# A decoder block on eight cores: x read in gathered parts up to a core's own tokens, and token blocks dealt first with last

## The edit

Part 0 of x comes as before. Parts 1 to 3 are no longer one direct transfer of SyncE, but three indirect ones (128 rows of 4 KB each) that GpSimd issues, ahead of its clearing of `mod[:, 2:6]`. Their row numbers come with the small input `cg`, are turned by the transposition that turns c, and copied into `x_idx` by VectorE. Where a part holds only tokens behind the core's own, its row numbers lie out of bounds and its rows are skipped: all three parts for token blocks 0 and 1, two for blocks 2 and 3, one for blocks 4 and 5, none for 6 and 7. VectorE clears parts 1 to 3 of `xa` first, so skipped ones are zero. Cores 0 to 7 now hold token blocks 0, 7, 1, 6, 2, 5, 3, 4.

```diff
--- before.py
+++ after.py
@@ -13,6 +13,8 @@
 P = 128
 SEQ, D = 512, 1024
 TOK = SEQ // CORES
+
+BLOCK_OF = (0, 7, 1, 6, 2, 5, 3, 4)
 ND = D // P
 HALF = 512
 POOL_G = 4
@@ -53,7 +55,7 @@
 A_LAST = N_A - 2 * KH
 
 STREAM = [("A", i) for i in range(A_ROWS)] + [("W", 0), ("W", 1)]
-X_AFTER = (("A", 0), ("A", 3))
+X_AFTER = ("A", 0)
 LAT_AFTER = (("A", 3), ("A", 5))
 TABLES_AFTER = ("A", A_ROWS - 1)
 STREAM += [("A", i) for i in range(A_ROWS, A_ROWS + 4)] + [("W", i) for i in range(W_GATE, W_GATE + 4)]
@@ -72,6 +74,7 @@
 GAIN_BANK = (7, None, 5, 1)
 Q_AT = 192
 NB = 8
+CGR = 2 * ND + KCH - 1
 
 
 
@@ -89,7 +92,7 @@
 NWD = 4
 
 
-def build(nc, xa_in, cg_in, b_ada, wstream, lat_w, tab_in, k_upT, row_in, keys, expert_uv, out):
+def build(nc, x_first, x_rest, cg_in, b_ada, wstream, lat_w, tab_in, k_upT, row_in, keys, expert_uv, out):
     base = (nc.sbuf_base + 31) // 32 * 32
     ctx = ExitStack()
     with ctx:
@@ -143,7 +146,8 @@
         rtmp = at("rtmp", 96.5, [P, 2, KCH, 2, ROPE // 2])
         sqk = at("sqk", 97.5, [P, KV_LORA])
         rxw = at("rxw", 99, [P, WIN])
-        cg_rows = at("cg_rows", 99.5, [2 * ND, P])
+        cg_rows = at("cg_rows", 99.5, [CGR, P])
+        x_idx = at("x_idx", 100, [P, KCH - 1], U32)
         csm = at("csm", 100.5, [P, 3, ND])
         mcol = at("mcol", 100.59375, [P, 2, ND])
         nmax = at("nmax", 100.71875, [P, PAIRS])
...
@@ -333,10 +339,8 @@
                     sp.wait_ge(s_ada if k0 == "A" else s_wused, b0 + 1)
                 sp.dma_start(ring[:, j % RING, :, :], wstream[j, :, 0:BLOCK].rearrange("p (k n) -> p k n", k=4)
                              ).then_inc(s_ring[j % RING], 16)
-                if (kind, b) in X_AFTER:
-                    i = X_AFTER.index((kind, b))
-                    c = (slice(0, 1), slice(1, KCH))[i]
-                    sp.dma_start(xa[:, c, :, :], xa_in[:, c, :, :]).then_inc(s_x[i], 16)
+                if (kind, b) == X_AFTER:
+                    sp.dma_start(xa[:, 0, :, :], x_first).then_inc(s_x[0], 16)
                 if (kind, b) in LAT_AFTER:
                     i = LAT_AFTER.index((kind, b))
                     k = slice(4 * i, 4 * i + 4)
@@ -360,6 +364,12 @@
             pool.wait_ge(s_ones, 1)
             nc.gpsimd.affine_select(out=ident, in_=ones[:], pattern=[[-1, P]], compare_op=ALU.is_equal, fill=0.0, base=0,
                                     channel_multiplier=1).then_inc(s_ident, 1)
+            pool.wait_ge(s_xidx, 1)
+            pool.wait_ge(s_zero_x, 1)
+            for c in range(1, KCH):
+                index = bass.IndirectOffsetOnAxis(ap=x_idx[:, c - 1:c], axis=0)
+                nc.gpsimd.indirect_dma_start(xa[:, c, :, :].rearrange("p k n -> p (k n)"), None, x_rest, index,
+                                             bounds_check=(KCH - 1) * P - 1, oob_is_err=False).then_inc(s_x[1], 16)
             nc.gpsimd.memset(mod[:, 2:6, :], 0.0).then_inc(s_zero_r, 1)
             nc.gpsimd.memset(eps[:], EPS).then_inc(s_eps, 1)
             pool.wait_ge(s_ident, 1)
@@ -424,7 +434,7 @@
             act.wait_ge(s_var, 1)
             a.activation(rxw[:], rxw[:], ACT.Sqrt).then_inc(s_std, 1)
 
-            act.wait_ge(s_x[1], 16)
+            act.wait_ge(s_x[1], 16 * (KCH - 1))
             for kh in range(KH):
                 for k in range(4 * kh, 4 * kh + 4):
                     a.activation(sqx[:, k, :].rearrange("p (c n) -> p c n", c=KCH), xa[:, :, k, :], ACT.Square
@@ -613,7 +623,9 @@
                 last.then_inc(s_mod, 1)
 
             v.memset(mod[:, 0:2, :], 0.0).then_inc(s_zero_c, 1)
+            v.memset(xa[:, 1:KCH, :, :], 0.0).then_inc(s_zero_x, 1)
             dve.wait_ge(s_ctr, 1)
+            v.tensor_copy(x_idx[:], bank[7][:, 2 * ND:CGR]).then_inc(s_xidx, 1)
             v.tensor_copy(csm[:, 0:2, :], bank[7][:, 0:2 * ND].rearrange("p (i k) -> p i k", i=2)).then_inc(s_csm, 1)
             dve.wait_ge(s_sig_c, 1)
             link(v.tensor_tensor(csm[:, 2, :], csm[:, 0, :], csm[:, 2, :], ALU.mult))
@@ -855,7 +867,7 @@
 
             pe.wait_ge(s_ident, 1)
             pe.wait_ge(s_c, 16)
-            nc.tensor.transpose(bank[7][:, 0:2 * ND], cg_rows[:], keep[0:2 * ND, 0:2 * ND]).then_inc(s_ctr, 1)
+            nc.tensor.transpose(bank[7][:, 0:CGR], cg_rows[:], keep[0:CGR, 0:CGR]).then_inc(s_ctr, 1)
             pe.wait_ge(s_x[0], 16)
             for k in range(ND):
                 e, j = divmod(k, 4)
@@ -1182,7 +1194,6 @@
     x = a["x"][0]
     k12 = np.concatenate([a["sub_keys1"][0], a["sub_keys2"][0]], axis=0)
     shared = {
-        "cg": np.concatenate([a["c"][0].reshape(ND, P), a["g_pre1"][0].reshape(ND, P)]),
         "b_ada": a["b_ada"][0].reshape(6, D),
         "wstream": stream(), "lat_w": lat_w,
         "k_upT": kvu[..., :NOPE].transpose(2, 1, 0),
@@ -1197,11 +1208,16 @@
     }
 
     def own(core):
-        first = core * TOK
+        first = BLOCK_OF[core] * TOK
         mine = slice(first, first + TOK)
         window = np.arange(first - PAST, first + TOK) if first else np.concatenate([TOK + np.arange(PAST), np.arange(TOK)])
         order = np.concatenate([window, np.setdiff1d(np.arange(SEQ), window)])
         pos = first + np.arange(P) % TOK
+        keys_of = x[order].reshape(KCH, P, ND, P).transpose(3, 0, 2, 1)
+
+        used = -(-max(first + TOK - P, 0) // P)
+        places = np.arange((KCH - 1) * P).reshape(KCH - 1, P)
+        places[used:] = (KCH - 1) * P
         mixed = {
             **tables, "rope_k": np.stack([t[order].reshape(KCH, P, ROPE // 2).transpose(1, 0, 2) for t in (cos, sin)], 1),
             "band": np.pad(band(first), ((0, P - WIN), (0, 0), (0, 0))),
@@ -1209,7 +1225,8 @@
             "place": pos[:, None].astype(f),
         }
         return {
-            "xa": x[order].reshape(KCH, P, ND, P).transpose(3, 0, 2, 1),
+            "x_first": keys_of[:, 0], "x_rest": keys_of[:, 1:].transpose(1, 0, 2, 3).reshape((KCH - 1) * P, ND * P),
+            "cg": np.concatenate([a["c"][0].reshape(ND, P), a["g_pre1"][0].reshape(ND, P), places.astype(f)]),
             "row": np.concatenate([order.astype(f)[None, :], a["g_post1"], a["g_pre2"], a["g_post2"]], 1),
             "tab": np.concatenate([mixed[name].reshape(P, -1) for name in TAB], 1),
         }
@@ -1219,7 +1236,7 @@
     for core in range(CORES):
         mine = {k: np.ascontiguousarray(v) for k, v in own(core).items()}
         in_maps.append({f"in_{k}": v for k, v in {**shared, **mine}.items()})
-    names = ("xa", "cg", "b_ada", "wstream", "lat_w", "tab", "k_upT", "row", "keys", "expert_uv")
+    names = ("x_first", "x_rest", "cg", "b_ada", "wstream", "lat_w", "tab", "k_upT", "row", "keys", "expert_uv")
     nc = bacc.Bacc("TRN2", target_bir_lowering=False, num_devices=1)
     args = []
     for name in names:
@@ -1228,5 +1245,5 @@
     args.append(nc.dram_tensor("out_0", (P, HALF), F32, kind="ExternalOutput").ap())
     build(nc, *args)
     r = run_bass_kernel_spmd(nc, in_maps, core_ids=list(range(CORES)))
-    rows = np.stack([r.results[core]["out_0"].reshape(2, TOK, HALF) for core in range(CORES)])
+    rows = np.stack([r.results[BLOCK_OF.index(b)]["out_0"].reshape(2, TOK, HALF) for b in range(CORES)])
     return rows.transpose(0, 2, 1, 3).reshape(1, SEQ, D)
```

More of the change, by code:

```diff
@@ L224, in build @@
         s_wr = sem("q_up_rope_doubled")
+        s_xidx = sem("x_places_ready")
+        s_zero_x = sem("x_cleared")
         s_xwn = sem("window_scaled")
```

## The program it belongs to

```python
def rmsnorm(x, gain):
    y = x * rsqrt(mean(x * x, -1) + 1e-6)
    return y * gain

mod = silu(c) @ w_ada + b_ada                  # (1024) @ (1024, 6*1024)
xn = rmsnorm(h, g_pre1) * (1 + scale1) + shift1
proj = xn @ w_in                               # pool channels | q latent | kv latent | rope key | gates
y_pool = multiscale_pool(x_pool, ...) @ w_pool_o   # looks at most 15 tokens back
y_mla = latent_attention(q_lat, kv_lat, k_rope, ...) @ w_mla_o   # causal over all earlier tokens
h = h + gate1 * rmsnorm((sigmoid(gate_a) * y_pool + sigmoid(gate_b) * y_mla) @ w_out, g_post1)
xn2 = rmsnorm(h, g_pre2) * (1 + scale2) + shift2
# peer: 8 heads, top 16 of 128*128 experts for each token; rows of expert_u and expert_v are gathered
y2 = peer(xn2, w_query, sub_keys1, sub_keys2, expert_u, expert_v)
h = h + gate2 * rmsnorm(y2, g_post2)
```

## Baseline

| | before |
|---|---|
| median of three runs | 394.26 us |
| the profiled execution: its own time | 392.27 us |
| its span on the slowest core (core 0) | 390.5 us |
| spans of cores 0 to 7 | 390.5, 390.0, 387.1, 390.4, 389.9, 385.7, 387.1, 386.3 us |
| busy share of the span: PE, DVE, ACT, POOL | 62%, 57%, 27%, 23% |
| transfers of core 0 | 126.77 MB, mean 325 GB/s |
| of it the gathers' queue (q0) and SyncE's (q1) | 67.11 MB, 59.30 MB |
| chain that ended last, by engine | DMA 43%, PE 25%, DVE 17%, issue 6%, ACT 5% |

### One profiled run, no edit

The page is one execution under the profiler, slowest core; times in us unless marked ns, Lnnn a source line. Parts: engine busy times, 40 slices in busy tenths (PEclk is TensorE's granted clock), DMA queues, the critical chain, the costliest instruction groups (busy, mean ns, idle before and its releaser), DMA issues.

```text
span 390.5 us, 3090 instructions; the slowest of 8 cores (385.7 to 390.5 us)
## 1 busy us (share of the span) xinstructions
PE 241.7 (62%) x957; PEld 94.2 (24%) x957; DVE 224.5 (57%) x467; ACT 105.7 (27%) x292; POOL 90.2 (23%) x93
## 2 busy tenths in 40 slices
PE   0639789998858503787428556565562656666564
PEld 0638766343212100354002001010000111000001
DVE  3679739982912095262498777984349733434333
ACT  2241221242002010042306222072220732222224
POOL 4038020000000000005414633236221273223100
PEclk9999699699999865699655865657555585555556
DMA  7999999999999999998999999999999999999991
GB/s 245 336 300 343 294 366 332 338 346 345 356 331 344 345 342 346 324 318 264 309 341 342 343 339 348 336 352 339 305 341 342 341 345 345 350 337 336 293 344 43
DMA packets 17846, 126.77 MB, mean 325 GB/s; under 512 B 2003, under 2 KB 2275, under 8 KB 2979
## 3 DMA queue, kind: packets, MB, share of 16 engines
q0 software_dynamic: 9360, 67.11, 50.5%
q1 hardware_dynamic: 8290, 59.30, 45.1%
q10 hardware_dynamic: 180, 0.16, 0.1%
HBM read 126.31 MB, written 0.26 MB: 324 GB/s over the span
## 4 chain that ended last, share of the span: by engine, by line
DMA 43%; PE 25%; DVE 17%; issue 6%; ACT 5%; POOL 2%; SPq 1%; DVEq 0%; POOLq 0%
DMA raw<-in_expert_uv,eidx 31%; PE bank L849 22%; DMA ring<-in_wstream 12%; DVE mod L585 6%; DVE raw L826 3%; PE bank L899 2%; POOL raw L398 2%; ACT wd L550 1%; SPq L334 1%; ACT wg L546 1%; ACT L542 1%; ACT L528 1%; DVE cand L794 1%; DVE cand L797 1%; ACT junk L488 1%
## 5 line engine op out<-in xcount | busy, mean ns | idle before, releaser
L849 PE MATMUL bank<-raw,wd 128*64 128x512 f32 x256 | 111.5, 991 | 85.8 <-ACT wd L550 85.8
L826 DVE SCALAR_TENSOR_TENSOR raw<-raw,xn2d 128x1024 f32<-128x1024 f32 x64 | 77.7, 1224 | 84.2 <-DMA raw<-in_expert_uv,eidx 84.1
L398 POOL DMA_INDIRECT raw<-in_expert_uv,eidx x63 | 69.8, 1108 | 235.7 <-DVE eidx L801 124.2
L585 DVE SCALAR_TENSOR_TENSOR mod<-ring,csm,mod 128x512 f32<-128x512 f32 x96 | 75.7, 789 | 6.3 <-DMA mod<-in_b_ada 3.2
L849 PEld LDWEIGHTS bank<-raw,wd 128*64 128x64 f32 x256 | 20.0, 196 | 175.7 <-ACT wd L550 165.9
L542 ACT ACTIVATE gel<-actv 128x1 f32<-128x1 f32 x64 | 12.9, 201 | 130.7 <-DVE raw L826 130.7
L849 PE MATMUL bank<-ring,xw 128*64 128x512 f32 (+1 forms) x80 | 21.8, 596 | 1.7 <-DMA ring<-in_wstream 1.7
L550 ACT ACTIVATE wd<-keep,wg 128x64 f32<-128x64 f32 x64 | 22.2, 348 | 2.1
L546 ACT ACTIVATE wg<-gate,gel 128x1 f32<-128x1 f32 x64 | 18.8, 294 | 2.1
L849 PE MATMUL bank<-ring,xn2T 128*64 128x256 f32 x128 | 15.6, 398 | 0.0
L899 PE MATMUL bank<-latw,xa 128*128 128x160 f32 x64 | 14.3, 396 | 1.4 <-ACT xa L439 1.4
(11 more groups left out here) (188 smaller groups left out, 249.2 us busy)
## 6 DMA issues: line engine op xcount, KB each, us to landing
ring<-in_wstream SPq DMA_DIRECT2D x50, 1024.0 KB, 17.5
latw<-in_lat_w SPq DMA_DIRECT2D x2, 832.0 KB, 26.4
tab<-in_tab SPq DMA_DIRECT2D x1, 1571.5 KB, 38.7
xa<-in_xa SPq DMA_DIRECT2D x1, 1536.0 KB, 20.9
key_sb<-in_keys SPq DMA_DIRECT2D x1, 1024.0 KB, 23.3
raw<-in_expert_uv,eidx POOLq DMA_INDIRECT x63, 19.8
xa<-in_xa SPq DMA_DIRECT2D x1, 512.0 KB, 7.8
wkT<-in_k_upT SPq DMA_DIRECT2D x1, 256.0 KB, 37.9
```

Of the source, the lines that this page charges most:

```text
L398: nc.gpsimd.indirect_dma_start(raw[:, n % NB].rearrange("p a d -> p (a d)"), None, expert_uv, index).then_inc(s_got[n % NB], 16)
L585: last = v.scalar_tensor_tensor(m, ring[:, ring_slot("A", i), k, :], csm[:, 2, 4 * kh + k:4 * kh + k + 1], m, ALU.mult, ALU.add)
L826: v.scalar_tensor_tensor(raw[:, n % NB, 0, :], raw[:, n % NB, 0, :], 1.0, xn2d[:].rearrange("p e n -> p (e n)"), ALU.mult, ALU.mult, accum ...
L849: return nc.tensor.matmul(o, l, r, start=bool(first), stop=bool(last))
```

## On the chip

The kernel now needs 1.2% more time.

The changed kernel takes 398.21 us (median of five runs, 397.56 to 406.21) against 394.26 us before: 1.24% slower, ratio 1.0124 with a 95% interval of 1.009 to 1.0157. The ratio leaves out the executions in which the cores of one die ran at a lower clock, so it differs a little from that of the medians. The range given was 390.5 to 394.9 us, so the time lies outside it, and on the wrong side of the time before.

A forecast was written before the change was run, and what follows sets the result against it. The prediction took the kernel to be bound by its transfers; 394.3 us less 1.6 us from bytes shared within a pair of cores, the late start absorbed, gave 392.7 us, range 390.5 to 394.9.

The forecast's parts named there:

- bound by its transfers: Whole kernel: DMA engines nine tenths busy or more in almost every slice after the first, compute waiting in queues behind them.
- some 3 us later: Start of the kernel: ScalarE waits for GpSimd's clearing behind three gathers, so the second w_ada block may start 3 us later.
- sooner through GpSimd's own queue: Start of the kernel: x comes beside the weight blocks, sooner than its second part's 24.4 us, and delays them.
- absorbed by full transfer queues: Start of the kernel: the some 3 us of lateness was expected to cost nothing, with transfer queues full.
- an estimate of 4.7 us: Cores with token blocks 0 and 1: 1.57 MB left out, at some 336 GB/s for one core.
- gain through their neighbour: Cores 1 and 3 save no bytes; pairs share some 672 GB/s, so 1.57 MB gives 2.3 us if shared evenly.
- 1.6 us were taken for it: Gain taken off the kernel's time for uneven sharing within a pair: 394.3 to 392.7 us.
- The estimate for the tail alone: End of the kernel: 1.57 MB at 413 instead of 336 GB/s gives 0.9 us.
- The way to be slower: Start not absorbed: heavy cores' queues dry for 3 us, sharing gives back only 1: 396.3 us; slower by over 0.5%: 0.12.
- The time forecast: Whole kernel: likeliest 392.7 us, range 390.5 to 394.9, with the late start absorbed.

## Looking back

### Why the prediction was wrong

The main cause of the slowdown is one wait of ScalarE. The change puts GpSimd's clearing of the bias rows' tile behind three gathers, which themselves wait for row numbers. ScalarE waits for that clearing, in order, ahead of the squares that start the whole compute chain: on core 0 the squares began at 16.33 us instead of 9.10. Moving the clearing back in front of the gathers, with all else of the change kept, gave 393.3 us; moving only ScalarE's wait behind its squares gave 393.34; the changed kernel takes 398.21. The other way round, the kernel before with nothing but a clearing that ends at about 15.5 us took 399.72 us instead of 394.14. The runs were made in different sessions, but the ratios to the kernel before, each from its own session, say the same: 0.998 for either repair, with intervals that end at 1.0017 and 1.0003, against 1.009 to 1.0157 for the change. So the wait costs about 5 us, and it alone turns the result.

Point by point:

- The kernel was said to be bound by its transfers, with compute waiting behind them. Right for the kernel before: its transfers were 0.99 busy in 60 to 80 us. After the change this no longer held: on core 0 the share in that window was 0.48 (167 GB/s instead of 335), with 0 GB/s for some 6.5 us in sum (ten slices of 0.65 us), and the chain that ended last began with ScalarE's wait and not with a weight block.
- GpSimd's clearing now stands behind the gathers and ScalarE waits for it, so the second block of `w_ada` was said to start some 3 us later. Right mechanism, wrong size. It started 6.45 us later (21.09 instead of 14.64). Three gathers of about 1.1 us and a clearing of 3.5 us were named, but not laid end to end from the time at which the row numbers are there. The chain was: numbers used at 8.38 us, gathers until 12.49, clearing until 16.03, squares at 16.33. The small input that carries the numbers landed at 6.99 us on core 0, 3 us later than the same input before; it began every step of this chain, and it had cost nothing while only c hung on it.
- The parts of x that are still read were said to come sooner through GpSimd's own queue. They did not. ScalarE could start on them at 23.6 to 28.4 us over the eight cores, where it was 23.7 to 25.2 before, latest on cores 1 and 3, which read all three parts. This did not decide the time: with the clearing first it was 22.95 to 28.63 us, and nothing was lost.
- The late start was expected to be absorbed by full transfer queues. This is the step that failed. Full queues show that compute was not late so far, not how late it may become. The reserve can be read from the ring of eight blocks of 1 MB. When core 0 issued its 17th block before the change, at 59.96 us, the 16th landed only at 74.1 us, so some 14 us of transfers were ahead. After the change two things used this up: the 17th block was issued at 71.16 us, 11.2 us later, because compute was late, and the 16th landed at 68.9 us, 5.2 us sooner (an estimate of 4.7 us is what 1.57 MB take at the 335 GB/s of before). Together that is 2.2 us more than the reserve, and the queue ran empty. The reserve at the next blocks before the change was smaller still, 10.3 us at the 18th and 6.3 us at the 28th. With the clearing first it was down to 2.8 and 1.9 us at these two and just lasted. So the bytes that core 0 saved did not pay for the wait: while compute was late, weights that came earlier only filled the ring sooner.
- How 6.45 us grew to 11 us on core 0: GpSimd's adds met a `w_ada` block (5.79 us instead of 3.11), so VectorE began the fifth block 7.7 us late (38.01 instead of 30.30), and TensorE began its first eight matmuls on ring weights for the pool branch 8.5 us late (64.84 instead of 56.31). These took 6.29 us instead of 3.61. The mean granted clock of TensorE in 60 to 72 us was 0.57, mostly the lower level of 1.2 GHz, where the same matmuls had run at 1.00, the level of 2.4 GHz (52 to 60 us before). The clock fell in the one kernel and not in the other, though TensorE had been busy for much the same time in the 8 us ahead of 60 us, 7.34 and 7.22 us.
- The cores with token blocks 7 and 6, which skip nothing, were said to gain through their neighbour, as two cores share some 672 GB/s (259 and 413 in the same 5 us before); 1.6 us were taken for it. No such gain shows in the time. With the wait mended, skipping rows or reading them all made 393.3 against 393.46 us. Over ten executions of each, core 0, which skips 1.57 MB, ended 4 us earlier with rows skipped, and its neighbour core 1 at 388.1 us in both; a neighbour speeds up only once the other stops (334 to 410 GB/s), in the last 5 us. The estimate for the tail alone, 0.9 us, is near the 1.1 us that this stretch of 5 us shows in one core's rows, but it did not come through to the time of the slowest core.
- The way to be slower was named (late VectorE blocks, ring slots freed late, the queues of the heavy cores dry for 3 us, 396.3 us), with a chance of 0.12 for slower. In the main it is what happened, and it cost 3.95 us by the medians where 2 were given. It was not the heavy cores that ran driest: in 60 to 80 us the DMA share was 0.76 to 0.88 on cores 1, 3, 5 and 7, and 0.48 to 0.59 on the light cores 0, 2 and 4 (the fourth light one, core 6, had 0.87).
- The time forecast, 392.7 us, was for a kernel in which the delay is absorbed. Such a kernel, with the clearing first, took 393.3 us, and its ratio to before, 0.998 (0.9943 to 1.0017), is no gain that can be told from none.

What stays open: how the 5 us divide between the late start itself, the collision with GpSimd's adds and the lower clock of TensorE. No run took one of the latter two away by itself. Where one of them came without the late start, no loss showed, though. With the clearing first, the adds met the fourth `w_ada` block (4.88 us instead of 3.10), and the kernel lost nothing. And before the change cores 1 and 3 had a granted clock of 0.61 and 0.54 in 52 to 60 us and ended at 390.0 and 390.4 us, like core 0 (390.5 us) with its 1.00. How the loss falls on the cores changes from one execution to the next: core 3 hardly lost in the profiled one (390.8 us), but over the four undisturbed executions it had 388.7 to 395.8 us, core 1 391.6 to 397.0 and core 0 392.2 to 399.2. What decides this was not looked into.

### What to carry to other kernels

When an instruction is put ahead of others in an engine's queue, follow every signal that stands behind it to whoever waits, and through that engine's own order: the cost is the wait of the next one in line, from the time at which the first input is there. A transfer queue that never runs dry doesn't say how much lateness it can bear. Read that from each issue: the time from the issue of a block to the landing of the block ahead of it is the reserve (here 14 us at the 17th block, 10 at the 18th, 6 at the 28th). A delay beyond the smallest reserve behind it leaves the queue empty, and it can grow on the way (here from 6.45 to 11 us). Bytes taken out of the queue make the reserve smaller. And if the slowest core sets the time, bytes saved on other cores are worth only what reaches the slowest: ask for its rate while its neighbour still reads.

### What was not expected of the hardware

The 9.5 KB input `cg` landed at 6.99 us on core 0, and the 8 KB one before at 3.96; over the eight cores it was 5.92 to 6.99 us against 3.96 to 5.32. It was issued at 0.83 us on core 0, as before (0.82). Nothing was run on what delayed it, so the cause stays open.

A gather whose rows are all out of bounds moves no bytes but isn't free. On core 0, where all three were such, they landed 9.8 to 13.9 us after their issue, against 11.4 to 18.1 us on core 1, which reads all three parts. GpSimd was as busy with each (1.06 to 1.26 us) as with a gather of the kernel before (1.11), and the queue's packets on core 0 rose from 9360 to 9792 with 67.11 MB in either kernel.
